# Value product of the first attention branch with the values standing, two heads on the column halves, and the division of the probabilities as the first step of the next tick

## The chip, the core and the metric

The kernel runs on one core of a Trainium2 chip. The core has a matrix engine (TensorE: PE in the profile, its weight loads PEld), a vector engine (VectorE, DVE), a scalar engine (ScalarE, ACT), a general engine (GpSimd, POOL) and a sync engine (SyncE, SP) that issues transfers. The metric is the time of one execution on the device in microseconds; the median of several runs is compared.

## The reference, cut to what matters

One encoder layer is applied to a prompt of 512 tokens and a sample of 256 tokens with the same weights. The change concerns the first branch's attention, eight query heads of 64 over two key heads:

```python
z = h @ w_in
qa, ka, va, qb, kb, vb, ga, gb = split(z)
# branch A: every query head x attends over key head x // 4, all tokens of its sequence
s = q @ k.T * 64 ** -0.5
p = softmax(s)                      # exp(s - max) / sum
o = p @ v
ya = o.reshape(S, 512) @ w_a_out
# branch B: dilated windows, three groups of four heads -> yb
mixed = sigmoid(ga) * ya + sigmoid(gb) * yb
x = x + mixed @ w_out
x = x + square(relu(rmsnorm(x) @ w_up)) @ w_down
```

## The kernel before, in words

All 768 tokens (six tiles of 128: four of the prompt, two of the sample) are worked on together, stage by stage. Every projection is an fp32 product in three parts: activations and weights are split into a high and a low half (`_hi`, `_lo`), and for each 128-row chunk of the weight the kernel does high·high (L644), low·high (L645) and high·low (L646). Weight chunks land in a ring in memory; ScalarE writes their high half (L875) and GpSimd the low half (L619, a "cut").

A function `make_schedule` writes one list of steps, and each engine walks that list from its start to its end and does its own part of each step. So the list fixes the order on every engine; semaphores only make an engine wait. The list for the stretch in question runs over units of projection (`kva`, `qk0`, `v12`, `qk1`, `qk2`, six token tiles each). A projection unit is cut in parts, and after each part `attend` adds one **tick** of attention; the tick number is the number of the attention unit. An attention unit of branch A is one head and one query tile of the prompt against four key tiles (32 of them), or two heads and one query tile of the sample against two key tiles each (8 of them). Branch B's units follow.

Tick i holds, in this order: `q_split(i+1)` (ScalarE copies the queries to `q_hi`, L1004, VectorE takes the rest, `q_lo`, L1348); `turn_p(i-2)` (TensorE transposes the probabilities, L739, ScalarE copies them to `probsT`, L1030); `scores(i)` (TensorE L704 and L705, VectorE the row maxima L1222 and L1223, ScalarE the exponential L1018 with its sum, the accumulator read); `pv(i-3)` (TensorE the value product, L758; VectorE takes it out with the division: the reciprocal L1257, the product L1258). At the end of a projection unit ScalarE takes it out of the accumulator (`tok`, L919, or `v_b`, L931); for query and key units VectorE then rotates it (L1188, L1192, L1193). In most unit ends two weight chunks are cut right there. After the last branch-A scores come paired scores of branch B (`scores_pair`, L729), which need the exponential of the unit before.

`pv` of branch A holds the transposed probabilities standing and moves the values through: `out_ps` then has tokens on its partitions, and 128 columns (both key heads), of which one half is used. The result `o_a` must be transposed before it meets `w_a_out`: in the stage of the first gates (`ga0`) six steps `turn_a` are put between the projection matmuls, each with four transposes (L831), a ScalarE copy with the factor 0.5 (L1035) and a VectorE rest (L1138). The product `ya0` waits for them. `probs` and `probsT` have two buffers, by `u % 2`.

## Time and profile before

| | |
|---|---|
| time, median of 3 runs | 1201.68 us (1200.57 to 1202.02) |
| profiled execution, its own time | 1201.91 us |
| its span, first to last instruction | 1200.1 us |
| mean granted TensorE clock | 0.995 |
| TensorE matmul busy | 1157.8 us, 96% |
| VectorE busy | 544.2 us, 45% |
| ScalarE busy | 409.2 us, 34% |
| GpSimd busy | 320.5 us, 27% |

The profile is of one execution. Times in a timeline are counted from the start of its span. A row names the engine, the line of the program, the tile written and the tiles read; a bracket at its end says how long the engine stood idle before it and what ended that. One fp32 matmul shows as two passes (two records).

### The profile page before, as it was taken

To read this page: it belongs to the slowest core of one execution; us is meant where nothing else is said; L and a number is where in the kernel's file an instruction comes from. 1 tells how busy PE (TensorE), PEld (TensorE's weight loads), DVE (VectorE), ACT (ScalarE), POOL (GpSimd) and SP (SyncE) were. 2 spreads that over 40 slices of the span, in tenths; PEclk is the share of its full clock that TensorE was granted. 3 is DMA by queue.
4 is the path that set the end of the run, shared out by engine and by line. 5 is a ranking of instruction groups with operands and counts; after the bars stand their busy time and mean duration, and the time that the engine had idled before them with its cause. 6 is when DMAs were issued, how large, how long until landed. Compare 5 with 4: busy or idle time off the path is not lost.

```text
span 1200.1 us, 16547 instructions
## 1 busy us (share of the span) xinstructions
PE 1157.8 (96%) x6222; PEld 1045.2 (87%) x6222; DVE 544.2 (45%) x976; ACT 409.2 (34%) x928; POOL 320.5 (27%) x244
## 2 busy tenths in 40 slices
PE   6898999999999999999999999999999999999997
PEld 4786899887889999999888989899898989898896
DVE  5866655465453341310714734445352635344354
ACT  6445666655455431221314321213030212213122
POOL 4331101011021241430704242415031332415020
PEclk9999999999999999999999999999999999999999
DMA  8022020110202030220520122222220122222202
GB/s 288 2 70 70 2 71 1 41 31 1 71 1 71 3 109 1 88 88 14 206 97 26 46 70 71 70 70 70 70 70 27 43 70 70 70 70 70 70 0 105
DMA packets 44820, 74.51 MB, mean 62 GB/s; under 512 B 7264, under 2 KB 15840, under 8 KB 44768
## 3 DMA queue, kind: packets, MB, share of 16 engines
q1 hardware_dynamic: 41472, 69.47, 17.4%
q10 hardware_dynamic: 3296, 4.34, 1.0%
q8 instruction: 34, 0.56, 0.2%
q14 instruction: 18, 0.15, 0.0%
HBM read 70.57 MB, written 3.22 MB: 61 GB/s over the span
## 4 chain that ended last, share of the span: by engine, by line
PE 88%; DVE 7%; issue 2%; ACT 2%; DMA 0%; POOL 0%; DVEq 0%; SPq 0%; ACTq 0%
PE unit_ps L644 19%; PE unit_ps L646 18%; PE unit_ps L645 18%; PE score_ps L646 7%; PE score_ps L644 7%; PE score_ps L645 7%; PE out_ps L758 4%; PE turn_ps L739 2%; DVE q_lo L1348 1%; PE score_ps L729 1%; PE turn_ps L815 1%; PE score_ps L704 1%; PE turn_ps L806 1%; PE turn_ps L844 1%; DVE mix_part L1324 1%
## 5 line engine op out<-in xcount | busy, mean ns | idle before, releaser
L619 POOL TENSOR_TENSOR ring_lo<-ring_whole,ring_hi 128x512 fp32r<-128x512 f32 x236 | 311.8, 1342 | 841.4 <-ACT ring_hi L875 841.3
L644 PE MATMUL score_ps<-act_hi,ring_hi 128*128 128x384 f32 x512 | 171.7, 335 | 0.0
L645 PE MATMUL score_ps<-act_lo,ring_hi 128*128 128x384 f32 x512 | 171.4, 335 | 0.0
L646 PE MATMUL score_ps<-act_hi,ring_lo 128*128 128x384 f32 x512 | 171.4, 335 | 0.0
L644 PE MATMUL unit_ps<-ring_hi,act_hi 128*128 128x512 f32 x384 | 164.3, 428 | 4.4 <-DVE act_lo L1134 2.3
L885 ACT ACTIVATE relu<-score_ps 128x384 f32<-128x384 f32 x64 | 31.5, 492 | 379.9 <-PE score_ps L646 379.9
L875 ACT ACTIVATE ring_hi<-ring_whole 128x512 fp32r<-128x512 f32 x236 | 143.2, 626 | 42.4 <-DMA ring_whole<-in_w_up 22.8
L646 PE MATMUL unit_ps<-ring_hi,u_lo 128*128 128x512 f32 x384 | 153.4, 399 | 0.0
L646 PE MATMUL unit_ps<-ring_hi,act_lo 128*128 128x512 f32 x384 | 152.4, 397 | 0.0
L645 PE MATMUL unit_ps<-ring_lo,act_hi 128*128 128x512 f32 x384 | 152.2, 396 | 0.0
L645 PE MATMUL unit_ps<-ring_lo,u_hi 128*128 128x512 f32 x384 | 151.5, 395 | 0.0
L644 PE MATMUL unit_ps<-ring_hi,u_hi 128*128 128x512 f32 x384 | 150.6, 392 | 0.0
L1212 DVE TENSOR_TENSOR x<-x,unit_ps 128x512 f32<-128x512 f32 x96 | 66.1, 689 | 176.8 <-PE unit_ps L646 176.8
L644 PEld LDWEIGHTS unit_ps<-ring_hi,act_hi 128*128 128x128 f32 x384 | 85.0, 221 | 16.8 <-DVE act_lo L1134 3.1
L645 PEld LDWEIGHTS score_ps<-act_lo,ring_hi 128*128 128x128 f32 x512 | 96.2, 188 | 0.3
L644 PEld LDWEIGHTS score_ps<-act_hi,ring_hi 128*128 128x128 f32 x512 | 96.2, 188 | 0.3
L646 PEld LDWEIGHTS score_ps<-act_hi,ring_lo 128*128 128x128 f32 x512 | 96.2, 188 | 0.0
L646 PEld LDWEIGHTS unit_ps<-ring_hi,act_lo 128*128 128x128 f32 x384 | 84.9, 221 | 11.9
L1203 DVE CAST u_hi<-usq 128x384 fp32r<-128x384 f32 x64 | 93.6, 1462 | 2.2
L645 PEld LDWEIGHTS unit_ps<-ring_lo,act_hi 128*128 128x128 f32 x384 | 85.9, 224 | 9.8
L645 PEld LDWEIGHTS unit_ps<-ring_lo,u_hi 128*128 128x128 f32 x384 | 72.1, 188 | 18.4
L644 PE MATMUL unit_ps<-act_hi,ring_hi 128*128 128x384 f32 x256 | 87.6, 342 | 0.3 <-DVE mix_part L1324 0.2
(139 smaller groups left out, 1663.0 us busy)
## 6 DMA issues: line engine op xcount, KB each, us to landing
ring_whole<-in_w_up SPq DMA_DIRECT2D x64, 256.0 KB, 4.3
ring_whole<-in_w_down SPq DMA_DIRECT2D x64, 256.0 KB, 4.9
ring_whole<-in_w_in SPq DMA_DIRECT2D x48, 256.0 KB, 5.1
ring_whole<-in_w_in SPq DMA_DIRECT2D x64, 128.0 KB, 3.0
ring_whole<-in_w_out SPq DMA_DIRECT2D x16, 256.0 KB, 4.4
x_in<-in_x_prompt SPq DMA_DIRECT2D x4, 512.0 KB, 7.0
ring_whole<-in_w_a_out SPq DMA_DIRECT2D x8, 256.0 KB, 4.5
x<-in_x_prompt ACTq DMA_DIRECT2D x4, 512.0 KB, 5.8
```

The lines of the kernel that those rows point to most:

```text
L619: pool.tensor_tensor(ring_lo[:, slot, :], ring_whole[:, slot, :], ring_hi[:, slot, :].bitcast(F32), ALU.subtract).then_inc(lo_cut, 1)
L644: pe.matmul(out, sta[0], mov[0], start=first, stop=False)
L645: pe.matmul(out, sta[0], mov[1], start=False, stop=False)
L646: return pe.matmul(out, sta[1], mov[0], start=False, stop=last)
L704: pe.matmul(out, q_hi[:, u % 2, j, :], k, start=True, stop=False)
L729: last = pe.matmul(score_ps[x][:, j * nk * P:(j + 1) * nk * P], q, k, start=True, stop=True)
L739: last = pe.transpose(turn_ps[n % 2][:, b * P:(b + 1) * P], probs[:, u % 2, b * P:(b + 1) * P], ident[:, :])
L758: last = pe.matmul(out, probsT[:, u % 2, b * P:(b + 1) * P], v, start=(j == 0), stop=(j == nk - 1))
L875: act.activation(ring_hi[:, slot, :], ring_whole[:, slot, :], ACT.Copy).then_inc(hi_cut, 1)
L885: act.activation(relu[:, v % 2, :], score_ps[v % 2][:, 0:HALF], ACT.Relu).then_inc(relu_done, 1)
L1203: dve.tensor_copy(u_hi[:, c, cols], usq[:, v % 2, :]).then_inc(u_cut, 1)
L1212: dve.tensor_tensor(part, part, unit_ps[w % 2][:, :], ALU.add).then_inc(unit_free[w % 2], 1)
```

## The change

It has two parts.

The value product of branch A turns its operands round: 64 columns of the values (one key head) stand, and the transposed probabilities move. `out_ps` then holds the transposed output, 64 rows for each head, so two heads fit on the two halves of one bank. Two neighbouring prompt units are done together in the `pv` step of the second (16 groups of 8 matmuls); a sample unit has its two heads on the halves (8 groups of 4 matmuls). `probsT` gets four buffers. The output lies as `w_a_out` needs it, so `turn_a` is gone; four steps `split_a` make the high and low halves of 128x768 pieces instead, and `ya0` waits for their count.

The division no longer fits the take-out, since the tokens lie on columns there. It becomes a step of its own, `divide(i-1)`, which is the first of tick i: VectorE waits for the exponential of unit i-1, takes the reciprocal of the sums and scales the probabilities in place. The transposes of a branch-A unit wait for that instead of for the exponential.

```diff
+            i = state["tick"]
+            if 0 <= i - 1 < len(units) and units[i - 1][0] == "A":
+                steps.append(("divide", i - 1))
             prepare()
...
-    left = iter(range(TILES))
+    left = iter(range(4))
...
-        t = next(left, None)
-        if t is not None:
-            steps.append(("turn_a", t))
+        c = next(left, None)
+        if c is not None:
+            steps.append(("split_a", c))
...
+def out_groups(units):
+
+    group, n = [], -1
+    for u, (branch, t, segs) in enumerate(units):
+        n += not (branch == "A" and t < PROMPT_TILES and u % 2)
+        group.append(n)
+    return group
...
-        probsT = sb(st, "probsT", [P, 2, 512])
+        probsT = sb(st, "probsT", [P, 4, 512])
...
-                    for t in (TILES - 2, TILES - 1):
-                        pe.wait_ge(*free_of(turn_free, plan.turn_no[("turn_a", t)]))
+                    pe.wait_ge(oa_ready, 4)
...
-                pe.wait_ge(expd, u + 1)
+                if units[u][0] == "A":
+                    pe.wait_ge(probs_scaled, u + 1)
+                else:
+                    pe.wait_ge(expd, u + 1)
...
+                if u + 1 < len(units) and group[u + 1] == group[u]:
+                    return
...
+                if branch == "A":
+                    if group[u - 1] == group[u]:
+                        pe.wait_ge(*free_of(turn_free, plan.turn_no[("turn_p", u - 1)]))
+                        pair = [(u - 1, 0), (u, 0)]
+                    else:
+                        pair = [(u, 0), (u, segs[0][2])]
+                    h, k0, nk = segs[0]
+                    v_cols = slice(h // A_GROUP * HD, (h // A_GROUP + 1) * HD)
+                    for j in range(nk):
+                        for x, (owner, b) in enumerate(pair):
+                            last = pe.matmul(bank[x * HD:(x + 1) * HD, 0:P], v_a[:, k0 + j, v_cols],
+                                             probsT[:, owner % 4, (b + j) * P:(b + j + 1) * P],
+                                             start=(j == 0), stop=(j == nk - 1))
+                            if j == nk - 1:
+                                last.then_inc(out_done, 1)
+                    return
...
+                elif kind == "split_a":
+                    c = s[1]
+                    act.wait_ge(out_read, group[-1] + 1)
+                    act.activation(oTa_hi[:, c, :], oT_a[:, c, :], ACT.Copy, scale=0.5).then_inc(oa_hi, 1)
...
+            def normalise(u):
+                branch, t, segs = units[u]
+                ns, width = len(segs), segs[0][2] * P
+                col = stat_col(branch, t, segs[0][0])
+                dve.wait_ge(expd, u + 1)
+                link(dve.reciprocal(den[:, col:col + ns], den[:, col:col + ns]))
+                for s in range(ns):
+                    part = probs[:, u % 2, s * width:(s + 1) * width]
+                    last = dve.tensor_scalar(part, part, den[:, col + s:col + s + 1], None, ALU.mult)
+                last.then_inc(probs_scaled, 1)
...
-                    link(dve.reciprocal(den[:, col:col + ns], den[:, col:col + ns]))
-                    dve.tensor_tensor(o_a[:, t, h * HD:(h + ns) * HD].rearrange("p (s d) -> p s d", d=HD),
-                                      src[:, :, h // A_GROUP, :],
-                                      den[:, col:col + ns].unsqueeze(2).broadcast_to([P, ns, HD]),
-                                      ALU.mult).then_inc(out_read, 1)
+                    dve.tensor_copy(oT_a[:, h // 2, t * P:(t + 1) * P], bank[:, 0:P]).then_inc(out_read, 1)
```

VectorE's order before, at the end of the second `qk0` unit and in the tick behind it (`rot` and `tok` are the rotation, `q_lo` the rest of the next queries, `neg_max` the maxima, `den` and `o_a` the take-out with its division):

```order
L1188 TENSOR_TENSOR rot<-tok,rope_b 128x8x8 x2
L1192 TENSOR_TENSOR tok<-tok,rope_b 128x8x16
L1193 TENSOR_TENSOR tok<-tok,rot 128x8x16
L1340 TENSOR_TENSOR kT_a<-turn_ps,kT_a 64x128 x2
L1348 TENSOR_TENSOR q_lo<-qT_a,q_hi 64x128 x2
L1222 TENSOR_REDUCE neg_max<-score_ps 128x1
L1223 SCALAR_TENSOR_TENSOR neg_max<-neg_max,q_scale 128x1
L1257 RECIPROCAL den<-den 128x1
L1258 TENSOR_TENSOR o_a<-out_ps,den 128x64
```

The same place of VectorE after the change:

```order
L1211 TENSOR_TENSOR rot<-tok,rope_b 128x8x8 x2
L1215 TENSOR_TENSOR tok<-tok,rope_b 128x8x16
L1216 TENSOR_TENSOR tok<-tok,rot 128x8x16
L1372 TENSOR_TENSOR kT_a<-turn_ps,kT_a 64x128 x2
L1278 RECIPROCAL den<-den 128x1
L1281 TENSOR_SCALAR probs<-probs,den 128x512
L1380 TENSOR_TENSOR q_lo<-qT_a,q_hi 64x128 x2
L1245 TENSOR_REDUCE neg_max<-score_ps 128x1
L1246 SCALAR_TENSOR_TENSOR neg_max<-neg_max,q_scale 128x1
L1293 COPY oT_a<-out_ps 128x128
```

The reciprocal has moved from behind the maxima to ahead of `q_lo`, the scaling of the probabilities is new there, and the take-out is a copy, which stands in every second prompt tick only.

VectorE's order before, from the last sample unit's `q_lo` to the first unit of branch B (`band_mask`):

```order
L1348 TENSOR_TENSOR q_lo<-qT_a,q_hi 64x256 x2
L1222 TENSOR_REDUCE neg_max<-score_ps 128x2
L1223 SCALAR_TENSOR_TENSOR neg_max<-neg_max,q_scale 128x2
L1257 RECIPROCAL den<-den 128x2
L1258 TENSOR_TENSOR o_a<-out_ps,den 128x128
L1222 TENSOR_REDUCE neg_max<-score_ps 128x2
L1223 SCALAR_TENSOR_TENSOR neg_max<-neg_max,q_scale 128x2
L1257 RECIPROCAL den<-den 128x2
L1258 TENSOR_TENSOR o_a<-out_ps,den 128x128
L1188 TENSOR_TENSOR rot<-tok,rope_b 128x8x8 x2
L1192 TENSOR_TENSOR tok<-tok,rope_b 128x8x16
L1193 TENSOR_TENSOR tok<-tok,rot 128x8x16
```

The same place after, from the last maxima but one:

```order
L1245 TENSOR_REDUCE neg_max<-score_ps 128x2
L1246 SCALAR_TENSOR_TENSOR neg_max<-neg_max,q_scale 128x2
L1293 COPY oT_a<-out_ps 128x128
L1278 RECIPROCAL den<-den 128x2
L1281 TENSOR_SCALAR probs<-probs,den 128x256 x2
L1245 TENSOR_REDUCE neg_max<-score_ps 128x2
L1246 SCALAR_TENSOR_TENSOR neg_max<-neg_max,q_scale 128x2
L1293 COPY oT_a<-out_ps 128x128
L1211 TENSOR_TENSOR rot<-tok,rope_b 128x8x8 x2
L1215 TENSOR_TENSOR tok<-tok,rope_b 128x8x16
L1216 TENSOR_TENSOR tok<-tok,rot 128x8x16
L1278 RECIPROCAL den<-den 128x2
```

The division of the last unit but one stands ahead of the last maxima, and that of the last unit behind the rotation of a projection unit.

TensorE's order before, over two prompt ticks (L644 to L646 are the projection matmuls between them):

```order
L739 MATMUL turn_ps<-ident,probs 128x128 x4
L704 MATMUL score_ps<-kT_a,q_hi 128x512
L705 MATMUL score_ps<-kT_a,q_lo 128x512
L758 MATMUL out_ps<-v_a,probsT 128x128 x4
...
L739 MATMUL turn_ps<-ident,probs 128x128 x4
L704 MATMUL score_ps<-kT_a,q_hi 128x512
L705 MATMUL score_ps<-kT_a,q_lo 128x512
L758 MATMUL out_ps<-v_a,probsT 128x128 x4
```

The same two ticks after (here L660 is the projection):

```order
L757 MATMUL turn_ps<-ident,probs 128x128 x4
L719 MATMUL score_ps<-kT_a,q_hi 128x512
L720 MATMUL score_ps<-kT_a,q_lo 128x512
L660 MATMUL unit_ps<-ring_hi,act_hi 128x512
...
L757 MATMUL turn_ps<-ident,probs 128x128 x4
L719 MATMUL score_ps<-kT_a,q_hi 128x512
L720 MATMUL score_ps<-kT_a,q_lo 128x512
L780 MATMUL out_ps<-probsT,v_a 64x128 x8
```

The first of the two ticks has no value product any more, and the second has eight matmuls of 64 rows.

## Rows read from the trace of the kernel before

**Rows 1.** The page: busy time of engines, and the chain that ended last.

```profile
PE 1157.8 (96%) x6222; PEld 1045.2 (87%) x6222; DVE 544.2 (45%) x976; ACT 409.2 (34%) x928; POOL 320.5 (27%) x244
...
PE 88%; DVE 7%; issue 2%; ACT 2%; DMA 0%; POOL 0%; DVEq 0%; SPq 0%; ACTq 0%
```

**Rows 2.** Waits from 104 to 256 us: total us, times, longest.

```profile
PEld score_ps L704 <- DVE q_lo L1348: 8.9, 9, 2.4
...
ACT tok L919 <- PE turn_ps L815: 1.8, 3, 1.2
ACT v_b L931 <- PE unit_ps L646: 1.6, 2, 1.3
```

**Rows 3.** The chain of the stretch from 104 to 256 us, by line.

```profile
by line: PE out_ps L758 15.2%; PE unit_ps L644 12.4%; PE unit_ps L646 11.4%; PE unit_ps L645 11.3%; DVE q_lo L1348 9.7%; PE turn_ps L739 6.9%; PE score_ps L704 5.7%; PE score_ps L705 4.2%; DVE tok L1193 4.1%; issue 3.0%; ACT q_hi L1004 2.8%
```

**Rows 4.** Timeline of two ordinary ticks: start, duration, engine, line.

```profile
133.54 0.19 ACT L1018 ACTIVATION_READ_ACCUMULATOR probs<-score_ps,neg_max,q_scale 128x1 f32 x1
133.63 0.61 ACT L1004 ACTIVATE q_hi<-qT_a 64x128 fp32r<-64x128 f32 x2
134.28 0.58 DVE L1348 TENSOR_TENSOR q_lo<-qT_a,q_hi 64x128 fp32r<-64x128 f32 x2 [1.12 <-ACT q_hi L1004]
...
145.96 0.19 ACT L1018 ACTIVATION_READ_ACCUMULATOR probs<-score_ps,neg_max,q_scale 128x1 f32 x1
146.17 0.63 ACT L1004 ACTIVATE q_hi<-qT_a 64x128 fp32r<-64x128 f32 x2
146.83 0.59 DVE L1348 TENSOR_TENSOR q_lo<-qT_a,q_hi 64x128 fp32r<-64x128 f32 x2 [1.26 <-ACT q_hi L1004]
```

**Rows 5.** Timeline of a unit's end with a weight cut.

```profile
140.08 0.60 ACT L919 ACTIVATE tok<-unit_ps 128x512 f32<-128x512 f32 x1 [0.45 <-PE turn_ps L815]
...
141.28 2.61 POOL L619 TENSOR_TENSOR ring_lo<-ring_whole,ring_hi 128x512 fp32r<-128x512 f32 x2 [9.81 <-ACT ring_hi L875]
...
142.75 1.58 DVE L1348 TENSOR_TENSOR q_lo<-qT_a,q_hi 64x128 fp32r<-64x128 f32 x2
```

**Rows 6.** Timeline of a unit's end with a rotation and no cut.

```profile
153.94 0.29 DVE L1193 TENSOR_TENSOR tok<-tok,rot 128x128 f32<-128x128 f32 x1
...
154.30 0.59 DVE L1348 TENSOR_TENSOR q_lo<-qT_a,q_hi 64x128 fp32r<-64x128 f32 x2
```

**Rows 7.** VectorE's prices: smallest, median, largest ns of L1203; groups (busy us, mean ns).

```profile
L1203 DVE CAST u_hi<-usq x64: 363/1479/1490, 660.7 to 1160.8; 128x384 fp32r<-128x384 f32 x64
...
L1257 DVE RECIPROCAL den<-den 128x1 f32<-128x1 f32 x32 | 5.0, 155 | 0.0
...
L1138 DVE SCALAR_TENSOR_TENSOR oTa_lo<-turn_ps,oTa_hi 128x512 fp32r<-128x512 f32 x6 | 4.1, 692 | 11.7 <-ACT oTa_hi L1035 11.7
```

**Rows 8.** Timeline of one value product on TensorE: weight loads, passes, next matmul.

```profile
152.95 1.09 PEld L758 LDWEIGHTS out_ps<-v_a,probsT 128*128 128x128 f32 x8
153.18 1.05 PE L758 MATMUL out_ps<-v_a,probsT 128*128 128x128 f32 x8
...
153.98 0.48 PE L644 MATMUL unit_ps<-ring_hi,act_hi 128*128 128x512 f32 x1
```

**Rows 9.** Timeline of a pair of scores on row halves, branch B.

```profile
288.36 1.16 PE L729 MATMUL score_ps<-qkT_c 64*128 64x128 f32 x16
...
289.46 0.55 PE L739 MATMUL turn_ps<-ident,probs 128*128 128x128 f32 x3
```

**Rows 10.** Timeline of the last two branch-A units.

```profile
257.14 0.20 ACT L1018 ACTIVATION_READ_ACCUMULATOR probs<-score_ps,neg_max,q_scale 128x1 f32 x1
...
257.71 0.57 ACT L1018 ACTIVATE probs<-score_ps,neg_max,q_scale 128x256 f32<-128x256 f32 x1
...
259.28 0.60 ACT L919 ACTIVATE tok<-unit_ps 128x512 f32<-128x512 f32 x1 [0.36 <-PE unit_ps L646]
...
262.77 0.60 PE L739 MATMUL turn_ps<-ident,probs 128*128 128x128 f32 x4
```

**Rows 11.** Timeline of one turn in the gate stage, and the matmuls around it.

```profile
407.19 0.60 PE L831 MATMUL turn_ps<-ident,o_a 128*128 128x128 f32 x4
407.54 0.42 PE L644 MATMUL unit_ps<-act_hi,ring_hi 128*128 128x384 f32 x1
407.80 0.34 PE L645 MATMUL unit_ps<-act_lo,ring_hi 128*128 128x384 f32 x1
407.98 0.35 PE L646 MATMUL unit_ps<-act_hi,ring_lo 128*128 128x384 f32 x1
```

More of the change, by code:

```diff
@@ L182, in attend @@
                     units.append(next_unit())
-            i = state["tick"]
             paired = i < len(units) and units[i][0] != "A" and i % 2 == 0
@@ L494, in build @@
         expd = sem("expd")
+        probs_scaled = sem("probs_scaled")
+        oa_hi = sem("oa_hi")
+        oa_ready = sem("oa_ready")
         out_done = sem("out_done")
@@ L555, in class_buffer @@
             return class_order(branch, t) % 4
+        group = out_groups(units)
         mix_order = [s[1] for s in steps if s[0] == "mix_hi"]
@@ L751, in pv @@
                     for j in range(nk):
-                        if branch == "A":
-                            v, out = v_a[:, k0 + j, :], out_ps[u % 2][:, s * P:(s + 1) * P]
-                        else:
-                            first = int(branch) * GW + h * HD
-                            v, out = v_b[:, k0 + j, first:first + HD], out_ps[u % 2][:, s * HD:(s + 1) * HD]
-                        last = pe.matmul(out, probsT[:, u % 2, b * P:(b + 1) * P], v, start=(j == 0),
-                                         stop=(j == nk - 1))
+                        first = int(branch) * GW + h * HD
+                        last = pe.matmul(bank[:, s * HD:(s + 1) * HD], probsT[:, u % 4, b * P:(b + 1) * P],
+                                         v_b[:, k0 + j, first:first + HD], start=(j == 0), stop=(j == nk - 1))
                         b += 1
-                last.then_inc(out_done, 1)
+                last.then_inc(out_done, 2)
             def up(i, v):
@@ L825, in _ @@
                     pv(s[1])
-                elif kind == "turn_a":
-                    n, t = plan.turn_no[s], s[1]
-                    pe.wait_ge(out_read, len(units))
-                    wait_bank(pe, turn_free, n)
-                    for c in range(4):
-                        last = pe.transpose(turn_ps[n % 2][:, c * P:(c + 1) * P],
-                                            o_a[:, t, c * P:(c + 1) * P], ident[:, :])
-                    last.then_inc(turned, 1)
                 elif kind == "turn_b":
@@ L1253, in take_out @@
                 col = stat_col(branch, t, h)
-                dve.wait_ge(out_done, u + 1)
+                if u + 1 < len(units) and group[u + 1] == group[u]:
+                    return
+                bank = out_ps[group[u] % 2]
+                dve.wait_ge(out_done, 2 * group[u] + 2)
                 if branch == "A":
-                    src = out_ps[u % 2][:, 0:ns * P].rearrange("p (s w d) -> p s w d", w=2, d=HD)
-                    link(dve.reciprocal(den[:, col:col + ns], den[:, col:col + ns]))
-                    dve.tensor_tensor(o_a[:, t, h * HD:(h + ns) * HD].rearrange("p (s d) -> p s d", d=HD),
-                                      src[:, :, h // A_GROUP, :],
-                                      den[:, col:col + ns].unsqueeze(2).broadcast_to([P, ns, HD]),
-                                      ALU.mult).then_inc(out_read, 1)
+                    dve.tensor_copy(oT_a[:, h // 2, t * P:(t + 1) * P], bank[:, 0:P]).then_inc(out_read, 1)
                 else:
@@ L1350, in _ @@
                     last.then_inc(queries_split, 1)
+                elif kind == "divide":
+                    normalise(s[1])
                 elif kind == "scores":
```

35 lines of the change are left out of this document (14 added, 21 removed).

## The prediction

> **What bounds the kernel now.** Read first the page's busy shares and its chain: TensorE is busy for 96% of the span and holds 88% of the chain [rows 1], so a microsecond of matmul looks like a microsecond of time. That average hides the stretch that the change works in, so the next view is the waits between 104 and 256 us, where the first branch's attention runs. There the matmul engine's queue waits 8.9 us for `q_lo` in 9 places, while the attention's own engines wait for TensorE only 1.8 + 1.6 us [rows 2]. The reader should see a ring: maxima on VectorE, exponential on ScalarE, `q_hi` on ScalarE, `q_lo` on VectorE, next scores. TensorE's work between two scores is nearly as long as one turn of the ring, but the ring is the longer of the two; matmul time taken from this stretch is given back as waiting once the ring's own 3.4 us of waiting for TensorE is used up. The same stretch's chain gives the value product (L758) 15.2% [rows 3], which speaks for the opposite; I come back to it as a rival.
>
> Third, the ring at single-instruction scale. In one kind of tick the accumulator read of the exponential starts at 133.54 and ends at 133.73, `q_hi` runs 133.63 to 134.24 and `q_lo` starts at 134.28; in the other the read ends at 146.15, `q_hi` starts only at 146.17 and `q_lo` at 146.83 [rows 4]. VectorE idles from the read to `q_lo`: 0.55 us in the first kind, 0.68 in the second. Into just this gap the division is put.
>
> **The change, part by part.**
>
> *The removed turn.* Six groups of four transposes stood between projection matmuls. From L831 at 407.19 to L645 at 407.80 there is 0.61 us, and the L644 to L645 step without a turn takes 0.17 (the pitch of its neighbours), so each turn costs 0.44 [rows 11], six 2.64. TensorE does not wait there and is the bound from there on. The four splits that replace them lie on ScalarE and VectorE, which are both under half busy overall [rows 1]; they have the whole first gate unit before `ya0` asks for them. Were that cover gone, one split (a 128x768 copy and a 128x768 two-input step) would delay `ya0` by some 1.5 us. So: **-2.6**.
>
> *The value product.* Before, eight passes start at 153.18 and the next projection matmul at 153.98, and the slower first matmul behind them makes the whole step about 0.90 [rows 8]. Two prompt units are 1.80. After, one group of 16 passes serves both, in pairs on two column halves. No row of this kernel has column halves. The nearest is the row halves of L729: 16 passes start at 288.36 and the next group at 289.46, so 1.10 with the way in and out [rows 9]; a pair costs what a single pass of L758 costs, plus about 0.2 around the group. I take that: -0.7 for each of 16 prompt pairs, and -0.25 for each of 8 sample units (0.90 to 0.65), -13.2 of TensorE time in all. The other bound is no overlap, 1.79 + 0.2 for a pair, a loss of 0.2 per group.
>
> What of this is time? In the 104 to 256 us stretch only the ring's waits for TensorE, **-3.4** [rows 2]; the rest becomes waiting for `q_lo`.
>
> *The division.* Per unit it adds a reciprocal (0.155, L1257, which now stands on the ring and not behind it) and one in-place scaling of 128x512 (for samples two of 128x256). No row has a TENSOR_SCALAR of that size with both sides in SBUF. Bounds: L1203, a 128x384 SBUF-to-SBUF conversion, takes 0.363 when nothing disturbs it (the smallest of its 64; its mean of 1.46 is with GpSimd at work), which is two elements a cycle, and scaled by its elements gives 0.43; L1138, 128x512 with two inputs, takes 0.69, one element a cycle [rows 7]. One tensor in and one out is nearer to L1203: 0.43. The Trainium skill's page "VectorE: DVE Perf Modes", section "The perf-mode tier table (the rule you actually need)", gives fp32 `tensor_scalar` twice the basic rate in SBUF; by it the scaling takes the lower bound too, and no run here shows that operation yet.
>
> Place by place, with a hand-over of 0.04 between engines:
> - Some 20 ordinary prompt ticks. First kind: read end 133.73, + 0.04 + 0.155 + 0.03 + 0.43 = 134.39, and `q_lo` behind it at 134.42 instead of 134.28, +0.14. Second kind: 146.15 + 0.66 = 146.81, `q_lo` at 146.84 instead of 146.83, nothing [rows 4]. Half and half, 0.07 x 20 = **+1.4**.
> - Five ticks at a unit's end with a weight cut. GpSimd's two cuts run from 141.28 to 143.89, and `q_lo`, queued behind the rotation, takes 1.58 for two pieces instead of 0.58 because it stands until the second cut is done [rows 5, 4]. The division now stands between rotation and `q_lo`: the scaling takes over the blocked time, and the two pieces of `q_lo` come behind it. Its own data time remains: +0.45 each, **+2.2**.
> - Two ticks with a rotation and no cut: rotation ends 154.23, `q_lo` starts 154.30 [rows 6]; now reciprocal and scaling come between, +0.55 each, **+1.1**.
> - In the ticks of the v units the division runs while ScalarE takes out the unit, before GpSimd starts, and in sample ticks before the last two the ring has no `q_lo` behind it for long: nothing.
>
> Ring: 1.4 + 2.2 + 1.1 = +4.7, less 3.4, **+1.3** by 256 us.
>
> *The last two units.* Behind the last `q_lo` the division stands ahead of the last maxima. exp of unit 38 ends at 257.34; before, the last maxima were through by then and the last exp began at 257.71 [rows 10]. Now come 0.04 + 0.157 + two scalings of 0.26 (L1203's rate) + maxima 0.68 + 0.16: it begins near 259.07, +1.36, and ends near 260.27. ScalarE's take-out of the unit, at 259.28 before, stands behind it and goes to 260.3; the rotation follows, GpSimd's cuts from about 261.5 to 264.1, and the last division behind both, so that its scalings are through at about 264.6. The last turn, L739 at 262.77 before, waits for that: +1.85, less 0.25 for each of two value products still to come: **+1.4**.
>
> *Sum:* +1.3 + 1.4 - 2.6 = +0.1. The profiled execution took 1201.91, so 1202.0; it lies 0.2 above the median of the runs, so **1201.8** against 1201.68. A difference under 0.2%, 2.4 us, is about what a measurement of this kernel cannot tell from none.
>
> **The rivals.**
>
> *Division hidden, faster.* If ScalarE mostly starts `q_hi` as in the second kind, and the blocked VectorE time swallows the scaling, the +4.7 and the tail's loss vanish: -3.4 - 1.25 (five tail products) - 2.6 = -7.2, 1194.5. For it: the idle 0.55 to 0.68 per tick. Against it: five ticks have no gap at all, as VectorE works without pause from the rotation to `q_lo`. If, as the 15.2% of rows 3 suggest, all matmul time counted, it would be -13.2 - 2.6 = -15.8, 1185.9; against that stand the 8.9 us that TensorE already waits.
>
> *Scaling at one element a cycle, slower.* At 0.69 every scaling on the ring is 0.26 longer: 20 + 5 + 2 places and the two in the tail, 29 x 0.26 = +7.5, 1209.3. It decides from 0.51 us for a scaling: 0.08 x 29 = 2.3 takes the time to the bound of 2.4. For it: L1138's rate, and that no row shows such a scaling; against it: L1138 reads two tensors and the scaling one.
>
> *Column halves one after the other, slower.* L758's passes come every 112 ns (eight in the 0.90 to the next matmul) [rows 8], and the rows don't tell whether loading or the moving columns set that; if loading does, two halves that share all rows may have to take turns. Then TensorE saves nothing. The longer ring still absorbs some 1.3 us of its waits, so 2.1 of the regained 3.4 and the tail's 1.25 are lost: 1205.2.
>
> A case beyond: loads that no longer hide. Rows show the eight loads of a product lying over its passes [rows 8], which have all rows in use. If each pass had to wait for its own load, a prompt pair would cost 16 x 0.224 = 3.6 instead of 1.8 and a sample unit 1.8 instead of 0.9: +35.8 over all, less the 8.9 that TensorE waits, 1229. The Trainium skill's page "TensorE: Matmul & The Clock Gate", section "Part 3: Packing small matmuls — row/col tiling", says that a weight load overlaps running matmuls only when it goes to other rows of the array; by it the halves, which share all rows, would come to this, and the trace so far contradicts it for full tiles.
>
> **How the numbers follow.** Chances: forecast 0.40 (same); hidden division 0.24 and all matmul time 0.03 (faster); slow scaling 0.18, serial halves 0.11, exposed loads 0.04 (slower). So faster 0.27, same 0.40, slower 0.33. The range from 1194 to 1209.5 leaves out the 0.03 and 0.04 and about a tenth at the edges; the forecast's own is 1199.3 to 1204.1.
>
> **What would show it.** In the profile after: the scaling at 0.43 undisturbed and over 1 us behind a cut; the ordinary period near 3.03; ScalarE's 3.4 us of waiting for TensorE near zero and the wait for `q_lo` above 15 us; 16 passes of a pair starting over 0.9 us; waits before the pair scores and the last turn near 259 to 265 us; no L831, no wait at `ya0`. Wrong if the stretch to 256 us ends over 3 us from 257.6, or if a split makes `ya0` wait.

## The result and the profile after

The changed kernel takes 1206.31 us, the median of 20 runs (1201.37 to 1208.69); the kernel before, in 20 runs, 1203.34 (1200.57 to 1206.15). The ratio is 1.002, with a 95% interval of 1.001 to 1.0029: slower by 2.4 us by that ratio (the two medians lie 3.0 apart), which is just the bound of 0.2% that the prediction set between "no change" and "slower". 1201.8 was forecast. The profiled execution took 1204.16 us, its span 1202.4; it is one of the quicker ones, so its profile shows only a part of the difference. From here on, a difference between runs in microseconds is the difference of their ratios, times some 1204 us.

The page of the changed kernel, in the line that answers to [rows 1]:

```profile
PE 1152.1 (96%) x6198; PEld 1026.3 (85%) x6198; DVE 561.4 (47%) x1006; ACT 408.5 (34%) x926; POOL 322.2 (27%) x244
```

TensorE has 5.7 us less to do and VectorE 17.2 more, and the page cannot say more than that. The waits of the stretch from 104 to 256 us answer to [rows 2]:

```profile
PEld turn_ps L757 <- DVE probs L1281: 12.9, 9, 3.2
...
PEld score_ps L719 <- DVE q_lo L1380: 7.1, 10, 1.9
...
ACT tok L944 <- PE turn_ps L848: 1.2, 2, 0.8
ACT probsT L1055 <- PE turn_ps L757: 0.7, 1, 0.7
DVE neg_max L1245 <- PE score_ps L720: 0.5, 1, 0.5
```

TensorE's queue waited 8.9 us here, for `q_lo`. It now waits 20.0: 7.1 for `q_lo` and 12.9 for the scaled probabilities, which its transposes need and which stand ahead of the scores in its order. The two waits for TensorE that the prediction counted, those of the take-outs, fell from 3.4 to 1.2 (the take-out of the v units waits no longer). They did not go to nothing, and with the copy `probsT` and the maxima VectorE and ScalarE still wait 2.4 us for TensorE.

One unit's end with a weight cut, which answers to [rows 5]:

```profile
130.05 2.59 POOL L635 TENSOR_TENSOR ring_lo<-ring_whole,ring_hi 128x512 fp32r<-128x512 f32 x2 [10.17 <-ACT ring_hi L900]
...
131.63 1.30 DVE L1281 TENSOR_SCALAR probs<-probs,den 128x512 f32<-128x512 f32 x1
...
132.85 0.57 DVE L1380 TENSOR_TENSOR q_lo<-qT_a,q_hi 64x128 fp32r<-64x128 f32 x2
...
132.99 0.66 PE L757 MATMUL turn_ps<-ident,probs 128*128 128x128 f32 x4 [2.24 <-DVE probs L1281]
...
134.14 1.56 PE L780 MATMUL out_ps<-probsT,v_a 128*64 128x128 f32 x16
```

The reader should see three things. The scaling takes over the blocked time behind GpSimd (1.30 us instead of the 0.49 that it takes undisturbed) and `q_lo` is quick behind it, as worked out. TensorE stands idle for 2.24 us. And the value product after that pause is slow: its 16 passes take 1.49 us to the next matmul. An undisturbed one, which answers to [rows 8], takes 1.02:

```profile
143.28 1.09 PE L780 MATMUL out_ps<-probsT,v_a 128*64 128x128 f32 x16
144.30 0.50 PE L660 MATMUL unit_ps<-ring_hi,act_hi 128*128 128x512 f32 x1
```

The busy time and the clock tell why. The view by stretches gives, for each stretch, length, busy time of each engine (PE, PEld, DVE, ACT, POOL), the granted TensorE clock, DMA share and GB/s. The changed kernel:

```profile
104.00:112.00 8.00, 5.63 (x21) 4.34 (x21) 6.39 (x18) 4.27 (x12) 2.59 (x2) 0.79 0.01 4
132.00:140.00 8.00, 7.01 (x38) 5.48 (x39) 5.57 (x16) 3.92 (x11) 0.64 (x1) 0.79 0.00 0
252.00:260.00 8.00, 7.48 (x42) 5.88 (x43) 5.56 (x18) 4.32 (x12) 0.00 (x0) 0.79 0.00 0
345.00:356.00 11.00, 8.79 (x45) 7.59 (x43) 5.16 (x12) 6.08 (x21) 2.59 (x2) 0.84 0.01 1
```

The same stretches of the kernel before:

```profile
104.00:112.00 8.00, 5.92 (x35) 4.86 (x33) 5.62 (x14) 4.53 (x12) 2.58 (x2) 1.00 0.00 1
132.00:140.00 8.00, 8.00 (x48) 6.95 (x49) 4.52 (x16) 4.81 (x12) 0.00 (x0) 1.00 0.01 2
252.00:260.00 8.00, 8.00 (x51) 7.60 (x49) 3.75 (x14) 6.13 (x18) 0.00 (x0) 1.00 0.00 0
345.00:356.00 11.00, 10.04 (x64) 8.98 (x65) 5.30 (x15) 6.57 (x21) 0.85 (x2) 1.00 0.01 1
```

0.79 over 8 us is a piece of 3.4 us at the lower of the two levels (1.2 instead of 2.4 GHz), 1.7 us of full speed lost. Both kernels have one more such piece, at 320 to 330 us, behind a pause of 1.82 us of TensorE. The mean clock of all runs says the same of more than one execution: its median is 0.989 in the 20 runs of the change (0.993 in the quickest, 0.988 in the slowest), and 0.993, 0.994 and 0.995 in the three sets of runs of the kernel before that go with the experiments.

Where the time came in shows in the maxima of four units (0, 36, 38 and 39, the last of the branch). Before:

```profile
101.05 0.69 DVE L1222 TENSOR_REDUCE neg_max<-score_ps 128x1 f32<-128x512 f32 x1 [0.21 <-PE score_ps L705]
...
244.76 0.69 DVE L1222 TENSOR_REDUCE neg_max<-score_ps 128x2 f32<-128x512 f32 x1
...
255.22 0.69 DVE L1222 TENSOR_REDUCE neg_max<-score_ps 128x2 f32<-128x512 f32 x1
...
256.42 0.68 DVE L1222 TENSOR_REDUCE neg_max<-score_ps 128x2 f32<-128x512 f32 x1
```

After:

```profile
101.35 0.69 DVE L1245 TENSOR_REDUCE neg_max<-score_ps 128x1 f32<-128x512 f32 x1 [0.20 <-PE score_ps L720]
...
246.04 0.69 DVE L1245 TENSOR_REDUCE neg_max<-score_ps 128x2 f32<-128x512 f32 x1
...
257.06 0.69 DVE L1245 TENSOR_REDUCE neg_max<-score_ps 128x2 f32<-128x512 f32 x1
...
259.94 0.69 DVE L1245 TENSOR_REDUCE neg_max<-score_ps 128x2 f32<-128x512 f32 x1
```

From the first to unit 36 it is 143.71 us before and 144.69 after, +1.0; to the last 155.37 and 158.59, +3.2. Of that 1.69 comes in between the last two maxima, so to unit 38, which lies at the 256 us of the prediction, it is +1.5. The end of the branch answers to [rows 10]:

```profile
263.50 2.62 POOL L635 TENSOR_TENSOR ring_lo<-ring_whole,ring_hi 128x512 fp32r<-128x512 f32 x2 [11.68 <-ACT ring_hi L900]
...
265.08 1.44 DVE L1281 TENSOR_SCALAR probs<-probs,den 128x256 f32<-128x256 f32 x2
...
266.58 0.66 PE L757 MATMUL turn_ps<-ident,probs 128*128 128x128 f32 x4 [0.92 <-DVE probs L1281]
```

The last scalings wait behind the rotation and GpSimd, and the last transposes for them, as forecast. The same projection matmul, looked up in both profiles and counted from the start of the span, gives the rest: 3.66 us late at 272, 5.25 at 405, 2.79 at 457 and 2.27 at the end. So 1.6 us are lost near 350, where the clock falls in the change and not in the kernel before, and 2.5 are won where the turns were.

### The profile page after: what moved, and what is told of

It reads as the page before. It is cut to its first block, busy times and chain, and to the rows that moved or that the text cites. A ratio compares the mean times of both kernels' runs of the same rounds, so it can differ in the third digit from the quotient of the medians.

```text
span 1202.4 us, 16504 instructions
## 1 busy us (share of the span) xinstructions
PE 1152.1 (96%) x6198; PEld 1026.3 (85%) x6198; DVE 561.4 (47%) x1006; ACT 408.5 (34%) x926; POOL 322.2 (27%) x244
## 4 chain that ended last, share of the span: by engine, by line
PE 85%; DVE 8%; issue 3%; ACT 2%; DMA 0%; POOL 0%; ACTq 0%; DVEq 0%
PE unit_ps L660 18%; PE unit_ps L662 18%; PE unit_ps L661 18%; PE score_ps L662 7%; PE score_ps L660 7%; PE score_ps L661 7%; PE turn_ps L757 2%; PE out_ps L791 2%; PE score_ps L744 1%; DVE q_lo L1380 1%; PE out_ps L780 1%; DVE probs L1281 1%; PE turn_ps L839 1%; PE turn_ps L848 1%; PE turn_ps L869 1%
## 5 line engine op out<-in xcount | busy, mean ns | idle before, releaser
L660 PE MATMUL score_ps<-act_hi,ring_hi 128*128 128x384 f32 x512 | 171.4, 335 | 0.0
L660 PE MATMUL unit_ps<-ring_hi,act_hi 128*128 128x512 f32 x384 | 164.0, 427 | 4.4 <-DVE act_lo L1157 2.3
L660 PE MATMUL unit_ps<-ring_hi,u_hi 128*128 128x512 f32 x384 | 150.6, 392 | 0.0
L660 PEld LDWEIGHTS unit_ps<-ring_hi,act_hi 128*128 128x128 f32 x384 | 85.4, 223 | 22.4 <-issue 4.4
L660 PEld LDWEIGHTS score_ps<-act_hi,ring_hi 128*128 128x128 f32 x512 | 96.1, 188 | 0.4
L1223 DVE SCALAR_TENSOR_TENSOR usq<-score_ps,relu 128x384 f32<-128x384 f32 x64 | 35.7, 558 | 114.7 <-ACT relu L910 114.7
```

The costliest lines, as they stand in the source:

```text
L660: pe.matmul(out, sta[0], mov[0], start=first, stop=False)
L1223: dve.scalar_tensor_tensor(usq[:, v % 2, :], score_ps[v % 2][:, 0:HALF], 0.0, relu[:, v % 2, :], ALU.max, ALU.mult).then_inc(u_squared[v % ...
```

## The experiments

The theory with which the runs began is the prediction's, called "ring" in them: the chain of VectorE and ScalarE from one unit's scores to the next sets the pace. "Matmul time" is the rival by which all of TensorE's time counts; "clock" the one by which the pauses cost through the clock. Ratios are against the kernel before on the same chip, with 95% intervals. Positions of a profile are counted from its own first maxima, as above, since executions differ by up to 2.6 us before them.

**The change without its division.**

```diff
-            if 0 <= i - 1 < len(units) and units[i - 1][0] == "A":
-                steps.append(("divide", i - 1))
...
-                if units[u][0] == "A":
-                    pe.wait_ge(probs_scaled, u + 1)
-                else:
-                    pe.wait_ge(expd, u + 1)
+                pe.wait_ge(expd, u + 1)
```

> The change without its division: neither reciprocal nor scaling is done, the transposes wait for the exponential as before, and the output is left without the division of branch A. Theory 'ring' (VectorE and ScalarE set the stretch to 256 us; the division lengthens it, and TensorE time taken out there comes back as waiting): against the kernel before, the 3.4 us that the ring waited for TensorE, 1.2 at the end of the branch and 2.5 of the turns are gained, -7 us, ratio 0.994; the maxima that stood at 251.3 come near 248, and TensorE still waits over 15 us in the stretch. Rival 'matmul time' (every microsecond of TensorE is time): -13.2 - 2.5, ratio 0.987, and TensorE waits no longer than before. Rival 'clock' (the loss comes from matmuls at the lower clock after pauses, whatever makes the pause): the pauses stay, ratio 0.998 or more.

0.9958 (0.9943 to 0.9974), -5.1 us. The maxima of units 0 and 36:

```profile
101.87 0.69 DVE L1240 TENSOR_REDUCE neg_max<-score_ps 128x1 f32<-128x512 f32 x1 [0.21 <-PE score_ps L718]
...
242.14 0.69 DVE L1240 TENSOR_REDUCE neg_max<-score_ps 128x2 f32<-128x512 f32 x1
```

That is 140.27 us where the kernel before has 143.71: 3.4 gained, the size of the ring's waits of [rows 2], though by the prediction's sum 13 us of TensorE time were taken out; TensorE's queue now waits 13.9 us for `q_lo`. So "matmul time" falls. (VectorE and ScalarE still wait 2.6 us for TensorE here, so that the two sizes are equal is in part chance.) But the rest is short of the ring's sum: the profile loses time with the clock at 248 to 256, 272 to 280 and 344 to 352 us.

**The division alone, on the kernel before.**

```diff
+            i = state["tick"]
+            if 0 <= i - 1 < len(units) and units[i - 1][0] == "A":
+                steps.append(("divide", i - 1))
...
-                    link(dve.reciprocal(den[:, col:col + ns], den[:, col:col + ns]))
-                    dve.tensor_tensor(o_a[:, t, h * HD:(h + ns) * HD].rearrange("p (s d) -> p s d", d=HD),
-                                      src[:, :, h // A_GROUP, :],
-                                      den[:, col:col + ns].unsqueeze(2).broadcast_to([P, ns, HD]),
-                                      ALU.mult).then_inc(out_read, 1)
+                    dve.tensor_copy(o_a[:, t, h * HD:(h + ns) * HD].rearrange("p (s d) -> p s d", d=HD),
+                                    src[:, :, h // A_GROUP, :]).then_inc(out_read, 1)
```

> The kernel before with the division alone: reciprocal and scaling as the first step of the next tick, the take-out a plain copy, the old value product and the turns kept. 'Ring': the stretch gets 4.7 to 6 longer, some 1.3 of it taken up by waits for TensorE that are there anyway, and the last two units 1.8 later: +5 to +6.5, ratio 1.0045 to 1.0055. 'Matmul time': TensorE is the bound and only waits for it at unit ends, +1 to +2, ratio 1.001 to 1.0015. 'Clock': TensorE is fuller than in the changed kernel, so the clock falls less, and the ratio is below the change's 1.002.

1.0046 (1.0028 to 1.0063), +5.5 us, inside the ring's range and far from the rival's.

```profile
102.50 0.69 DVE L1229 TENSOR_REDUCE neg_max<-score_ps 128x1 f32<-128x512 f32 x1 [0.20 <-PE score_ps L709]
...
249.46 0.69 DVE L1229 TENSOR_REDUCE neg_max<-score_ps 128x2 f32<-128x512 f32 x1
```

To unit 36 it is 146.96 us, 3.25 more than the kernel before, and 3.8 more by unit 38; for the stretch to 256 us +4.7 less 1.3 was worked out. So the division's price on the kernel before is near the one worked out; the clock (0.992, median, beside 0.995) may have a share in it. The two halves add up to +0.4 us, where the whole measured +2.4.

**The value products done twice.**

```diff
+                    for again in range(2):
                         for j in range(nk):
...
-                            if j == nk - 1:
+                                if again and j == nk - 1:
```

> The change with each value product of branch A done twice, the second overwriting the first: about 16 x 0.82 + 8 x 0.39 = 16 us more of TensorE in the stretch. 'Ring': TensorE waits 20 us there in the changed kernel, so 0 to 4 us are lost, ratio 1.002 to 1.0055. 'Matmul time': +16, ratio 1.0155. 'Clock': the pauses fill up, the clock stays up, and it is faster than the change, ratio 1.001 or less.

1.0094 (1.0079 to 1.0109), which is 9 us over the change, and all three theories miss. A pair of products takes 1.90 us to the next matmul instead of 1.02, in 16 places, a sample's 1.02 instead of 0.59, in 8: 17.5 us more, of which half counts. The ring now waits for TensorE in other places:

```profile
ACT v_b L957 <- PE unit_ps L662: 3.9, 4, 2.1
...
ACT tok L945 <- PE turn_ps L849: 3.0, 5, 0.8
```

TensorE's waits are bunched behind the units' ends, and work added in the other ticks cannot use them; that would explain the half. The clock (0.990, median) hardly rose either: the added work stands elsewhere than in the pauses.

**The two heads one after the other.**

```diff
-                    for j in range(nk):
-                        for x, (owner, b) in enumerate(pair):
+                    for x, (owner, b) in enumerate(pair):
+                        for j in range(nk):
```

> The change with the two heads of a value product one after the other, all key tiles of the first half of the columns and then all of the second, so that no two passes on different halves stand next to each other. If neighbours on two halves run at the same time (pairs 7 ns apart, 0.82 us for 16 passes in the changed kernel), 16 passes now take about 1.65 to 1.8 us. 'Ring': this costs 0 to 4 us all the same, ratio 1.002 to 1.0055. 'Matmul time': 16 x 0.85 + 8 x 0.4 = +17, ratio 1.016.

1.0046 (1.0033 to 1.0059), 3 us over the change. The price is smaller than expected, 1.51 us instead of 1.02 for a prompt pair, and nothing for samples:

```profile
144.50 1.58 PE L780 MATMUL out_ps<-probsT,v_a 128*64 128x128 f32 x16
146.01 0.50 PE L660 MATMUL unit_ps<-ring_hi,act_hi 128*128 128x512 f32 x1
```

Passes of one half start 109 ns apart; where the second head's begin, starts 5 to 6 and then 51 to 58 ns apart show that TensorE still overlaps the two halves at this seam. Of the 7.8 us, 40% counts.

**The division behind the maxima**, where VectorE waits for `q_hi` anyway.

```diff
-            if 0 <= i - 1 < len(units) and units[i - 1][0] == "A":
-                steps.append(("divide", i - 1))
...
                 steps.append(("scores", i))
+                if units[i][0] == "A":
+                    if i:
+                        steps.append(("divide", i - 1))
+                    if i == 39:
+                        steps.append(("divide", i))
```

> The change with its division moved within the tick: reciprocal and scaling of unit i-1 stand behind the maxima of tick i, where VectorE waits for q_hi anyway; the last unit's follows at once. The transposes still stand ahead of the scores on TensorE. 'Ring': the ring is as short as without the division, but in the ticks behind a unit's end the transposes now wait for a scaling that comes about 1.5 us later than q_lo, and the scores stand behind them: between the run without division and the change, ratio 0.997 to 1.000. 'Clock': the pauses of TensorE stay or grow, 1.001 or more.

1.0147 (1.0133 to 1.0162): the ring misses by 18 us, on the slow side; "clock" said 1.001 or more and gave no size. The waits of the stretch from 104 to 256 us name what the ring left out:

```profile
PEld turn_ps L760 <- DVE probs L1284: 31.1, 13, 4.5
...
ACT probsT L1058 <- PE turn_ps L760: 11.5, 10, 3.2
DVE neg_max L1248 <- PE score_ps L723: 11.2, 10, 3.0
```

The scaling comes later, so the transposes do, and the scores and ScalarE's copy of the transposed probabilities, which stand behind them, hold up the ring. The clock fell further too: its median is 0.985 instead of 0.989, and in the profile it is 0.93 in this stretch, 0.97 in the change. How much of the 18 us is the order and how much the clock was not separated.

**The same with the scores ahead of the transposes.**

```diff
+            if i < len(units) and units[i][0] == "A":
+                steps.append(("scores", i))
             if 0 <= i - 2 < len(units):
                 steps.append(("turn_p", i - 2))
...
+                if u >= 2:
+                    pe.wait_ge(expd, u - 1)
```

> As the run before, and the scores of a branch-A tick stand ahead of its transposes on TensorE (and the exponential ahead of the copy of the transposed probabilities), so that no scores wait for a scaling. 'Ring': as good as the run without division, or better at the last two units: maxima of the ordinary ticks 2.6 earlier than in the kernel before, ratio 0.995 to 0.997. If it is the division's work, and not its place, that costs, it stays at 1.002.

1.0151 (1.0132 to 1.017): no better, where 0.995 to 0.997 was expected. The list orders all engines at once, and the copy `probsT` has moved on ScalarE between the exponential and `q_hi`:

```profile
143.42 0.19 ACT L1051 ACTIVATION_READ_ACCUMULATOR probs<-score_ps,neg_max,q_scale 128x1 f32 x1
143.51 0.59 ACT L1063 ACTIVATE probsT<-turn_ps 128x512 f32<-128x512 f32 x1
143.99 0.62 ACT L1037 ACTIVATE q_hi<-qT_a 64x128 fp32r<-64x128 f32 x2
```

In the kernel before, `q_hi` began 0.09 or 0.21 us after the read began [rows 4]; here it begins 0.57 or 0.70 after it, so each ordinary turn of the ring pays 0.48 us on ScalarE for the 0.07 that the division had cost it on VectorE. The profile has some 23 such turns up to unit 36, which makes 11 of the 17 us by which that unit is later; the rest is not accounted for, and the clock is low here as well (0.985, median). Whether the late division would pay with the copy left in its place was not tried.

**Only the last two divisions moved**, behind the last maxima.

```diff
-            if 0 <= i - 1 < len(units) and units[i - 1][0] == "A":
+            if i < 39 and 0 <= i - 1 < len(units) and units[i - 1][0] == "A":
...
+                if i == 39:
+                    steps.extend([("divide", 38), ("divide", 39)])
```

> The change with only the divisions of the last two units moved: both stand behind the last maxima, everything before is the change. 'Ring': the last maxima come 1.2 us behind the last but one again and not 2.9, and the last transposes wait no more for the scaling: 1.5 to 2.3 us less than the change, ratio 1.000 to 1.0007. If the end of the branch is covered by TensorE's work, no difference to the change, 1.002.

1.0012 (1.0001 to 1.0022), 1.0 us less than the change, a little under what was expected; the intervals overlap, so by itself it shows little. From unit 38's maxima to the last, the profile is 0.72 us longer than the kernel before, where the change is 1.69.

**TensorE's pauses filled in the change.**

```diff
+                wait_bank(pe, turn_free, n)
+                for _ in range({0: 16, 3: 8, 6: 16, 36: 20, 39: 4}.get(u, 0)):
+                    pe.transpose(turn_ps[n % 2][:, 0:P], ident[:, :], ident[:, :])
                 if units[u][0] == "A":
                     pe.wait_ge(probs_scaled, u + 1)
                 else:
                     pe.wait_ge(expd, u + 1)
-                wait_bank(pe, turn_free, n)
```

> The change with TensorE kept at work in its longest pauses: ahead of the wait for the scaled probabilities of units 0, 3, 6, 36 and 39, 16, 8, 16, 20 and 4 transposes of the identity (0.11 us each) into the bank that the transposes then overwrite. 'Clock': the stretches at half clock near 104 to 112, 132 to 140 and 252 to 260 us are gone, and 1.5 to 4 us with them, ratio 0.999 to 1.0008. 'Ring': half clock there only slows what waits anyway; within 0.5 us of the change, ratio 1.002.

0.9968 (0.9956 to 0.998): 6 us less than the change, by 64 useless transposes. The median clock rises from 0.989 to 0.995, and the stretches that had been at 0.79 are at full clock, while the one near 350, which was not filled, is not (0.84, as in the change):

```profile
104.00:112.00 8.00, 7.37 (x44) 6.09 (x43) 4.91 (x14) 4.72 (x13) 2.60 (x2) 1.00 0.17 66
132.00:140.00 8.00, 7.71 (x56) 6.05 (x55) 6.10 (x15) 4.64 (x13) 2.20 (x2) 1.00 0.01 2
252.00:260.00 8.00, 7.28 (x47) 6.37 (x48) 5.55 (x18) 4.32 (x12) 0.02 (x1) 1.00 0.00 0
```

One more stretch that was not filled differs all the same, first in the change, then here, with the same pause of 1.82 us ahead of it:

```profile
320.00:330.00 10.00, 8.18 (x41) 7.07 (x40) 4.73 (x12) 5.56 (x18) 2.61 (x2) 0.83 0.01 2
```

```profile
320.00:330.00 10.00, 8.18 (x53) 7.46 (x51) 5.39 (x14) 6.02 (x19) 2.60 (x2) 1.00 0.00 0
```

The 6 us are more than the clock theory's 1.5 to 4. The two profiled executions differ by 2.4 us only (1204.16 and 1201.76), so where the rest of the 6 lies is not shown. The question was then how much of it is the change's and how much any kernel's, so both were filled.

**The kernel before with its pauses filled.** The transposes of the identity are put in by a helper, here ahead of the waits of the scores, of branch B's paired scores and of unit 3's transposes:

```diff
+            def filled(bank, count):
+                for _ in range(count):
+                    pe.transpose(bank[:, 0:P], ident[:, :], ident[:, :])
...
+                filled(bank, {2: 15, 8: 4, 11: 4, 38: 15}.get(u, 0))
                 pe.wait_ge(queries_split, u + 1)
...
+                    n = plan.turn_no[("turn_p", u - 2)]
+                    wait_bank(pe, turn_free, n)
+                    filled(turn_ps[n % 2], {44: 10, 50: 5, 56: 12, 62: 16}.get(u, 0))
                     pe.wait_ge(maxed, u)
...
+                filled(turn_ps[n % 2], {3: 7}.get(u, 0))
                 pe.wait_ge(expd, u + 1)
```

> The kernel before with transposes of the identity (0.11 us each) in its own pauses of TensorE: 15, 4, 4 and 15 ahead of the waits of the scores of units 2, 8, 11 and 38, 7 ahead of the transposes of unit 3, and 10, 5, 12 and 16 ahead of the paired scores of units 44, 50, 56 and 62 of branch B. 'Clock' (long pauses let the granted clock fall, and more of them do so in the changed kernel): the kernel before has a clock of 0.994 and so less to gain than the change, 1 to 3 us, ratio 0.9975 to 0.999. If the filling helps by something else, it helps as much here as in the change, 0.995.

0.9981 (0.9972 to 0.999), -2.3 us, median clock 0.996.

**The change with all its pauses filled.** Those of the filled run above (and four transposes ahead of unit 9's), 7 and 11 ahead of the scores of units 20 and 26, and the paired scores as in the kernel before.

> The change with all its pauses filled: those of the filled run before (units 0, 3, 6, 9, 36, 39), and the scores of units 20 and 26 (7 and 11 transposes) and the same four paired scores of branch B as in the filled kernel before. 'Clock': as the filled run or 1 to 2 us better, ratio 0.995 to 0.997, mean clock over 0.996; and its distance to the filled kernel before is what the change is worth with no loss by the clock, by the prediction's sum about nothing (-2 to +2 us).

0.9973 (0.9964 to 0.9983), median clock 0.996: no gain over the run with 64 transposes, whose interval it overlaps. Against the filled kernel before that is -1.0 us. Neither of the two has a piece at the lower clock between 100 us and the end of branch B, and that is meant by "an even clock" below; the transposes that are put in are work of their own, so it is not a comparison free of cost. The maxima of units 0, 36 and 39, first of the filled change, then of the filled kernel before:

```profile
103.35 0.69 DVE L1254 TENSOR_REDUCE neg_max<-score_ps 128x1 f32<-128x512 f32 x1 [0.21 <-PE score_ps L725]
...
246.79 0.69 DVE L1254 TENSOR_REDUCE neg_max<-score_ps 128x2 f32<-128x512 f32 x1
...
260.74 0.69 DVE L1254 TENSOR_REDUCE neg_max<-score_ps 128x2 f32<-128x512 f32 x1
```

```profile
101.52 0.69 DVE L1231 TENSOR_REDUCE neg_max<-score_ps 128x1 f32<-128x512 f32 x1 [0.21 <-PE score_ps L710]
...
245.35 0.69 DVE L1231 TENSOR_REDUCE neg_max<-score_ps 128x2 f32<-128x512 f32 x1
...
257.03 0.68 DVE L1231 TENSOR_REDUCE neg_max<-score_ps 128x2 f32<-128x512 f32 x1
```

To unit 36 it is 143.44 us against 143.83, so the ring is 0.4 shorter at an even clock; to the last 157.39 against 155.51, +1.9. So from unit 36 to the last the change loses 2.3 us, as much as without filling (+3.2 less 1.0): this part is not a matter of the clock. 1.69 of it lies between the last two maxima again, so to unit 38 it is +0.2.

**No division, pauses filled.** The run without division and the same helper at its own waits: scores of units 2, 8, 11, 20, 26, 38, transposes of unit 3, and the paired scores.

> The change without its division (output left without the division of branch A), with its own pauses filled: scores of units 2, 8, 11, 20, 26, 38 (15, 9, 3, 7, 11, 20 transposes), the transposes of unit 3 (8), and the four paired scores of branch B. 'Clock' and 'ring' together: the 2.6 us of the stretch, 1.2 at the end of the branch and 2.5 of the turns, less what the pauses cost the kernel before: 6 to 9 us, ratio 0.9925 to 0.995. If only the division's run had been hurt by the clock, the same as without filling, 0.9958.

0.9913 (0.9896 to 0.9929), -10.5 us, better than expected, and 5.4 less than the same without filling.

```profile
102.27 0.69 DVE L1249 TENSOR_REDUCE neg_max<-score_ps 128x1 f32<-128x512 f32 x1 [0.20 <-PE score_ps L723]
...
242.73 0.69 DVE L1249 TENSOR_REDUCE neg_max<-score_ps 128x2 f32<-128x512 f32 x1
```

To unit 36 that is 140.46 us, 3.4 less than the filled kernel before and 3.0 less than the filled change. Over the whole kernel the product and the removed turns, without the division, are worth 8.2 us at an even clock (0.9981 to 0.9913), and the division costs 7.2 of them (0.9913 to 0.9973).

**The filled change with the last two divisions later.** Both edits together, without the filling of unit 39.

> The filled change with the last two divisions behind the last maxima: 'ring' gives another 1.2 to 2 us to the filled change, ratio 0.9935 to 0.9955, the fastest here that computes everything. If TensorE's work covers the end of the branch, no difference to the filled change.

0.9946 (0.9931 to 0.9961), 1197.55 us: 3.2 us less than the filled change, more than the 1.2 to 2 expected, and the fastest here that computes everything. It beats both kernels, and the kernel before with its pauses filled by 4.2 us.

## Why the prediction was right where it was, and where it was not

The time lies in the range, and the sum is close to what the change is worth at an even clock: +0.1 was forecast, -1.0 measured between the two filled kernels. The ring's term of that sum is right only by luck: to unit 38, at 256 us, +1.3 was forecast, and the profile of the change has +1.5, but with the clock's loss in it; at an even clock it is +0.2. That is about the 1.1 us by which the sum is off. The 2.4 us that were measured lie on the edge between two of its cases, and what pushed them there, some 3.4 us (the 5.7 that filling gains in the change less the 2.3 that it gains in the kernel before), is not a term of it.

- **The step that failed** is "the rest becomes waiting for `q_lo`", taken as free. The waiting came, 20.0 us of it, but only 7.1 is for `q_lo`, of which over 15 was named; 12.9 is for the scaled probabilities, which the prediction did not name as a wait of this stretch. And it costs: after pauses of 1.8 to 2.8 us in the profile of the change the granted clock is at the lower level for about 3.4 us, and a part of that is lost (1.2 us by unit 36, 144.69 against the filled 143.44, and 1.6 near 350). Filling shows it: the change gains 5.7 us (1.002 to 0.9973), the kernel before 2.3. No rival of the prediction held the clock.
- **The product's price was nearly right.** 16 passes with pairs 7 ns apart, 1.02 us to the next matmul; 1.10 was taken from row halves. Counted as the prediction counts the product before (0.90, with the slower matmul behind it) the group costs 1.22, since the matmul behind it is 0.10 slower and its first pass starts 0.10 later behind the scores; so a pair saves nearer to 0.6 us than 0.7. "Serial halves" and "exposed loads" fall. The loads (137 ns busy, median, where pairs of passes start 103 ns apart) lie over the passes although the halves share all rows, so the rule of the Trainium skill's page "TensorE: Matmul & The Clock Gate", section "Part 3: Packing small matmuls — row/col tiling", that only a load to other rows overlaps, does not hold here.
- **That only the ring's 3.4 us count was right** in size for taking away: 3.4 without division, filled or not. For adding it is not: 40 to 50% of what two runs added counts.
- **The ring's +4.7 was nearly right on the kernel before**: 3.8 by unit 38, where 3.4 followed from it. In the change it is too much. To unit 36, with one of the five unit ends behind a cut still to come, 4.2 of the 4.7 are due; the division costs 3.0 us there when both runs are filled (140.46 to 143.44), and the 4.4 of the unfilled ones (140.27 to 144.69) holds the clock's loss. The ordinary ticks cost what was worked out on average, but not tick by tick: both kinds are 0.07 us longer, where 0.14 and nothing were worked out. The scaling is 0.486 us, and not 0.43: the changed kernel's line gives the smallest, median and largest ns, and the smallest is that of the 256-wide form.

```profile
L1281 DVE TENSOR_SCALAR probs<-probs,den x48: 340/486/1315, 107.1 to 266.2; 128x512 f32<-128x512 f32 x32, 128x256 f32<-128x256 f32 x16
```

  From 0.340 us for 256 to 0.486 for 512 columns it is 0.57 ns for each. The prediction's 0.43 does not follow from its own row: 0.363 us for 384 columns, scaled by its elements, is 0.484, and that is what was measured. It lies below the 0.51 from which the rival of 0.69 us would have decided.
- **The end of the branch was somewhat under-sized**: +1.36 was worked out for the last exponential, and the last two maxima are 1.69 us further apart; +1.4 was forecast in all, and from unit 38 to the projection matmul at 272 the profile of the change loses 1.8. (The terms given for the last exponential add up to 258.9 and not to 259.07.) Moving the last two divisions alone is worth 1.0 us, and 3.2 when the pauses are filled, 2.0 of it by the last maxima.
- **The turns** gave 2.5 of 2.6 us, and nothing waits at `ya0` for the splits.
- "Division hidden" falls by the runs of the division alone and of none.

What stays open: why the same pause of 2.21 us before a paired score of branch B is followed by the lower clock in the change (0.84 in the stretch) and not in the profiled execution of the kernel before (1.00). In that execution pauses of 2.08 and 2.12 us, near 105 and 249 us, are not followed by it either, and one of 1.82 is. The length of a pause alone does not decide it in these profiles; which of the pauses cost in the median run, some 2 us slower than the profiled one, no profile shows.

## What to carry to other kernels

Time freed on an engine that then only waits is not merely lost: on TensorE a pause can be followed by the lower clock and make the change slower than the sum of its parts, so look at the granted clock by stretches as soon as a change makes TensorE wait, and try useless matmuls in the pause before judging the change. Price an instruction that is put on a ring from the gap of its own tick, and expect work behind a shared rotation or a GpSimd cut to pay in full. A step moved in a list that orders every engine moves on all of them: read the order of the engine that is not meant, too.

## What the hardware showed that was not expected

Sixty-four transposes of the identity (an estimated 7 us of TensorE, as they start 0.11 us apart) make the change 6 us faster. Heads written one after the other to two column halves still overlap at the seam (starts 5 to 58 ns apart in place of 109), so that alternating them gains 0.49 us for 16 passes and not 0.8. A pause of TensorE of about 2.2 us is followed by the lower clock in some executions and not in others.
